# Down projection of a decoder layer as seven Strassen block products instead of one blocked matmul

## The edit

The operand f (512 tokens x 2816) is kept whole in float32 as f_nat, and w_down is loaded as four raw blocks of 1408 x 512. Both are taken as 2x2 blocks, and seven block products are formed, each over 256 tokens, 11 row blocks and 512 columns, in six pieces (five of two row blocks, one of one). For each piece ScalarE makes the high parts of the right and the left operand and VectorE the low parts, in two buffers each. Sums and differences of weight blocks are made in place by GpSimd, sums of blocks of f by VectorE (and one set by GpSimd), piece by piece. Three products are copied out of PSUM by ScalarE; VectorE and GpSimd combine the products, apply the gate and add the residual. Cut to its core:

```diff
-DN_KTS = ((0, 4), (4, 8), (8, 12), (12, 16), (16, 20), (20, 22), (20, 22), (0, 4), (4, 8), (8, 12), (12, 16), (16, 20))
+N_DN = 42
+def dn_of(n):
+    p, c = divmod(n, 6)
+    return p, c, slice(2 * c, min(2 * c + 2, 11))
...
-        f_hi = place("f_hi", R + 0, [P, FT, S], F32R)
-        f_lo = place("f_lo", R + 44, [P, FT, S], F32R)
+        f_nat = place("f_nat", R + 0, [P, FT, S])
+        KH, HS = FT // 2, S // 2
+        dn_raw = [place(f"dn_raw{j}", at, [P, KH, HW]) for j, at in enumerate((R + 44, R + 66, 0))]
+        a_hi = [place(f"a_hi{b}", 40 + 4 * b, [P, 2, HS], F32R) for b in range(2)]
+        a_lo = [place(f"a_lo{b}", 42 + 4 * b, [P, 2, HS], F32R) for b in range(2)]
+        b_hi = [place(f"b_hi{b}", 56 + 16 * b, [P, 2, HW], F32R) for b in range(2)]
+        b_lo = [place(f"b_lo{b}", 60 + 16 * b, [P, 2, HW], F32R) for b in range(2)]
+        a_sum_parts = [place("a_sum_0", 32, [P, 8, HS]), place("a_sum_1", 48, [P, 3, HS])]
+        a_tmp = [place(f"a_tmp{b}", at, [P, 2, HS]) for b, at in enumerate((51, 53, R + 109))]
+        p_one = place("p_one", 64, [P, 2, HW])
+        p_five = place("p_five", 68, [P, 2, HW])
+        p_seven = place("p_seven", 22, [P, 2, HW])
...
+        def a_sum(c):
+            return a_sum_parts[0][:, 2 * c:2 * c + 2, :] if c < 4 else a_sum_parts[1][:, 2 * c - 8:min(2 * c - 6, 3), :]
+        def f_part(c, k_half, t_half):
+            return f_nat[:, KH * k_half + 2 * c:KH * k_half + min(2 * c + 2, KH), HS * t_half:HS * (t_half + 1)]
+        def left_of(n):
+            p, c, ks = dn_of(n)
+            kw = ks.stop - ks.start
+            return [f_part(c, 0, 0), a_sum(c), a_tmp[n % 3][:, 0:kw, :], a_tmp[n % 3][:, 0:kw, :], a_sum(c),
+                    f_part(c, 1, 1), f_part(c, 1, 0)][p]
+        def right_of(n):
+            p, c, ks = dn_of(n)
+            return dn_raw[(0, 0, 1, 2, 0, 0, 1)[p]][:, ks, :]
...
+            def load_block(j, k_half, n_half, slot=None):
+                sp.dma_start(dn_raw[j if slot is None else slot][:],
+                             a["w_down"][0][k_half * KH * P:(k_half + 1) * KH * P, n_half * HW:(n_half + 1) * HW]
+                             .rearrange("(k p) n -> p k n", p=P)).then_inc(dn_in[j], 16)
...
+                if i == 2:
+                    sp.wait_ge(x1_half, NBLK)
+                    sp.wait_ge(x1_made, NBLK)
+                    load_block(0, 0, 0)
+                if i == 3:
+                    load_block(1, 0, 1)
...
+            load_block(2, 1, 1)
...
+            sp.wait_ge(dn_split, 18)
+            load_block(3, 1, 0, slot=1)
...
+            def block_sum(c, dst, x, y, p_split):
+                ks = dn_of(c)[2]
+                if p_split is not None:
+                    pool.wait_ge(dn_split, 6 * p_split + c + 1)
+                pool.tensor_tensor(dst[:, ks, :], x[:, ks, :], y[:, ks, :], ALU.subtract).then_inc(b_summed, 1)
+            s0, s1, s2 = dn_raw
+            pool.wait_ge(dn_in[1], 32)
+            for c in range(6):
+                block_sum(c, s0, s1, s0, 0)
+            pool.wait_ge(dn_in[2], 32)
+            for c in range(6):
+                block_sum(c, s1, s2, s1, None)
+            for c in range(6):
+                pool.wait_ge(dn_split, 6 + c + 1)
+                pool.tensor_tensor(a_sum(c), a_sum(c), f_part(c, 0, 0), ALU.subtract).then_inc(b_summed, 1)
+            for c in range(6):
+                block_sum(c, s0, s2, s0, None)
+            pool.wait_ge(p_copied, 2)
+            pool.wait_ge(gate2_ready, 1)
+            for t in range(2):
+                pool.tensor_tensor(gated2[t][:], p_one[:, t, :], gate2_row[:, 0:HW], ALU.mult).then_inc(pool_seq, 1)
+            pool.wait_ge(pool_seq, 9)
+            for t in range(2):
+                pool.tensor_tensor(x1[:, t, 0:HW], x1[:, t, 0:HW], gated2[t][:], ALU.add).then_inc(pool_seq, 1)
...
+            pool.wait_ge(dn_in[3], 32)
+            for c in range(6):
+                block_sum(c, s0, s1, s0, 4)
...
+                pool.tensor_tensor(p_seven[:, t, :], p_seven[:, t, :], p_one[:, t, :], ALU.add).then_inc(pool_seq, 1)
...
+            def down(n, t):
+                p, c, ks = dn_of(n)
+                bank = (t_ps, s_ps, tile_ps, s_ps, o_ps, tile_ps, t_ps)[p][t]
+                first, last = c == 0, c == 5
+                kw, tok, s = ks.stop - ks.start, slice(t * P, (t + 1) * P), n % 2
+                for k in range(kw):
+                    pe.matmul(bank[:], a_hi[s][:, k, tok], b_hi[s][:, k, :], start=first and k == 0, stop=False)
+                    pe.matmul(bank[:], a_hi[s][:, k, tok], b_lo[s][:, k, :], start=False, stop=False)
+                    mm = pe.matmul(bank[:], a_lo[s][:, k, tok], b_hi[s][:, k, :], start=False, stop=last and k == kw - 1)
+                if last:
+                    mm.then_inc(dn_made, 1)
+                elif t == 1:
+                    mm.then_inc(dn_used, 1)
...
+                pe.wait_ge(dn_split, n + 1)
+                for t in range(2):
+                    down(n, t)
...
+            def dn_high(n):
+                p, c, ks = dn_of(n)
+                kw = ks.stop - ks.start
+                if n < 2:
+                    wait_tile_made(act, TL_GU + 41)
                 else:
+                    wait_dn_used(act, n - 2)
+                if c == 0 and p in (0, 3, 6):
+                    act.wait_ge(dn_in[{0: 0, 3: 2, 6: 3}[p]], 32)
+                if p in (1, 2, 4, 5):
+                    act.wait_ge(b_summed, {1: 0, 2: 6, 4: 18, 5: 24}[p] + c + 1)
+                act.activation(b_hi[n % 2][:, 0:kw, :], right_of(n), ACT.Copy).then_inc(dn_hi, 1)
+                if p in (1, 2, 3):
+                    act.wait_ge(a_summed, 6 * (p - 1) + c + 1)
+                if p == 5 and c == 0:
+                    wait_tile_out(act, TL_GU + 42)
+                    wait_tile_out(act, TL_GU + 43)
+                act.activation(a_hi[n % 2][:, 0:kw, :], left_of(n), ACT.Copy).then_inc(dn_hi, 1)
...
+            def copy_product(p):
+                bank, dst = {0: (t_ps, p_one), 1: (s_ps, p_five), 2: (tile_ps, p_seven)}[p]
+                for t in range(2):
+                    act.wait_ge(dn_made, 2 * p + t + 1)
+                    act.activation(dst[:, t, :], bank[t][:], ACT.Copy).then_inc(p_copied, 1)
...
+            def dn_sum(n):
+                p, c, ks = dn_of(n)
+                if p == 1:
+                    x, y, dst, op = f_part(c, 0, 1), f_part(c, 1, 1), a_sum(c), ALU.add
+                elif p == 2:
+                    x, y, dst, op = f_part(c, 0, 0), f_part(c, 0, 1), left_of(n), ALU.subtract
+                elif p == 3:
+                    dve.wait_ge(b_summed, 12 + c + 1)
+                    x, y, dst, op = f_part(c, 1, 0), a_sum(c), left_of(n), ALU.subtract
+                else:
+                    return
+                if p > 1:
+                    dve.wait_ge(dn_split, n - 2)
+                dve.tensor_tensor(dst, x, y, op).then_inc(a_summed, 1)
+            def dn_low(n):
+                p, c, ks = dn_of(n)
+                kw, s = ks.stop - ks.start, n % 2
+                dve.wait_ge(dn_hi, 2 * n + 1)
+                dve.tensor_tensor(b_lo[s][:, 0:kw, :], right_of(n), b_hi[s][:, 0:kw, :].bitcast(F32), ALU.subtract)
+                dve.wait_ge(dn_hi, 2 * n + 2)
+                dve.tensor_tensor(a_lo[s][:, 0:kw, :], left_of(n), a_hi[s][:, 0:kw, :].bitcast(F32), ALU.subtract) \
+                    .then_inc(dn_split, 1)
...
+            def after_low(n):
+                if n in (26, 27):
+                    t = n - 26
+                    dve.wait_ge(dn_made, 7 + t)
+                    dve.wait_ge(p_copied, 4)
+                    dve.wait_ge(pool_seq, 11)
+                    dve.tensor_tensor(gated2[t][:], s_ps[t][:], p_five[:, t, :], ALU.add).then_inc(dn_read, 1)
+                if n in (31, 32):
+                    t = n - 31
+                    dve.wait_ge(dn_made, 9 + t)
+                    dve.tensor_tensor(p_one[:, t, :], o_ps[t][:], p_one[:, t, :], ALU.add).then_inc(dn_read, 1)
...
+            def last_left(t):
+                dve.wait_ge(dn_made, 13 + t)
+                dve.wait_ge(x2_half, NBLK)
+                link(dve.tensor_tensor(gated2[t][:], t_ps[t][:], gate2_row[:, 0:HW], ALU.mult))
+                dve.tensor_tensor(x1[:, t, 0:HW], gated2[t][:], x1[:, t, 0:HW], ALU.add).then_inc(x2_made, 1)
+            last_left(0)
+            finish(0, 2)
+            finish(1, 3)
+            last_left(1)
+            finish(2, 0)
+            finish(3, 1)
...
```

More of the change, by code:

```diff
@@ L322, in hybrid_block @@
         gate2_row = place("gate2_row", R + 119, [P, D])
[L323 removed]
+        gfin_row = place("gfin_row", 26, [P, D])
         t_raw = [place(f"t_raw{b}", 32 + 8 * b, [P, 4, HW]) for b in range(2)]
@@ L511, in hybrid_block @@
         h2_ready = sem("h2_ready")
-        f_hi_made = sem("f_hi_made")
-        f_split = sem("f_split")
+        dn_in = x_in
+        dn_hi = sem("dn_hi")
+        dn_split = sem("dn_split")
```

(177 more changed lines are left out.)

13 lines of the change are left out of this document (5 added, 8 removed).

## The computation

```python
f_g, f_u = jnp.split(h2 @ w_gate_up[l], 2, axis=-1)
x = x + gt2 * ((jax.nn.silu(f_g) * f_u) @ w_down[l])
...
return rmsnorm(x, g_final)
```

## The kernel as it stood

| | before |
|---|---|
| median of 3 runs | 988.35 us |
| the profiled execution's own time | 987.96 us |
| span of its trace | 986.2 us |
| PE busy | 971.9 us (99%) |
| DVE busy | 494.0 us (50%) |
| ACT busy | 380.7 us (39%) |
| POOL busy | 80.2 us (8%) |
| PE's share of the chain that ended last | 95% |
| mean granted TensorE clock | 0.998 of full speed |

### Its profile

One profiled execution on the slowest core, in us unless ns is written; L12 is line 12 of the kernel. 1 busy time (PEld: TensorE's weight loads), 2 busy tenths in 40 slices (PEclk: granted clock), 3 DMA queues, 4 the chain that ended last, 5 costly groups with the idle time before them and its releaser, 6 DMA issues.

```text
span 986.2 us, 12710 instructions
## 1 busy us (share of the span) xinstructions
PE 971.9 (99%) x4937; PEld 807.2 (82%) x4937; DVE 494.0 (50%) x847; ACT 380.7 (39%) x686; POOL 80.2 (8%) x113
## 2 busy tenths in 40 slices
PE   7999999999999999999999999999999999999997
PEld 4778888878889977888788888988888888888886
DVE  4764778833458556565655555634334334321323
ACT  5355332255578666632222225432222222211322
POOL 1500000000023312100000011000000000000401
PEclk9999999999999999999999999999999999999999
DMA  8742845312223211264646651224443334232412
GB/s 329 239 125 86 265 141 166 111 44 74 87 87 87 76 33 44 66 233 139 213 138 214 245 171 43 71 79 124 142 153 113 106 106 150 86 109 83 129 43 86
DMA packets 88803, 124.18 MB, mean 126 GB/s; under 512 B 4952, under 2 KB 70069, under 8 KB 88626
## 3 DMA queue, kind: packets, MB, share of 16 engines
q1 hardware_dynamic: 88082, 117.03, 36.7%
q0 software_dynamic: 528, 6.22, 2.0%
q10 hardware_dynamic: 144, 0.26, 0.1%
HBM read 119.77 MB, written 8.45 MB: 130 GB/s over the span
## 4 chain that ended last, share of the span: by engine, by line
PE 95%; issue 2%; POOL 1%; DMA 1%; SPq 0%; DVE 0%; ACT 0%; POOLq 0%; DVEq 0%
PE tile_ps L877 19%; PE tile_ps L878 18%; PE tile_ps L879 18%; PE t_ps L1153 2%; PE o_ps L1185 2%; PE tile_ps L1336 1%; PE s_ps L1336 1%; PE t_ps L1336 1%; PE tile_ps L1335 1%; PE s_ps L1335 1%; PE t_ps L1335 1%; PE tile_ps L1334 1%; PE s_ps L1334 1%; PE t_ps L1334 1%; PE s_ps L1138 1%
## 5 line engine op out<-in xcount | busy, mean ns | idle before, releaser
L877 PE MATMUL tile_ps<-h_hi,w_hi 128*128 128x512 f32 x736 | 291.0, 395 | 0.0
L878 PE MATMUL tile_ps<-h_lo,w_hi 128*128 128x512 f32 x736 | 286.9, 390 | 0.0
L879 PE MATMUL tile_ps<-h_hi,w_lo 128*128 128x512 f32 x736 | 286.8, 390 | 0.0
L1861 DVE TENSOR_TENSOR w_lo<-w_raw,w_hi 128x2048 fp32r<-128x2048 f32 (+3 forms) x60 | 130.6, 2176 | 155.8 <-ACT w_hi L1460 154.5
L877 PEld LDWEIGHTS tile_ps<-h_hi,w_hi 128*128 128x128 f32 x736 | 138.1, 188 | 36.1 <-issue 6.9
L879 PEld LDWEIGHTS tile_ps<-h_hi,w_lo 128*128 128x128 f32 x736 | 138.2, 188 | 29.4
L878 PEld LDWEIGHTS tile_ps<-h_lo,w_hi 128*128 128x128 f32 x736 | 138.2, 188 | 27.3 <-issue 0.2
L1460 ACT ACTIVATE w_hi<-w_raw 128x2048 fp32r<-128x2048 f32 (+3 forms) x60 | 107.3, 1788 | 43.8 <-DMA w_raw<-in_w_branch_c_dram 10.8
L1858 DVE TENSOR_TENSOR t_lo<-t_raw,t_hi 128x2048 fp32r<-128x2048 f32 (+1 forms) x15 | 32.8, 2184 | 85.6 <-ACT t_hi L1458 85.5
L1458 ACT ACTIVATE t_hi<-t_raw 128x2048 fp32r<-128x2048 f32 (+1 forms) x15 | 27.0, 1799 | 81.5 <-PE s_ps L1336 53.5
L1605 ACT ACTIVATE nl<-nl,cst 128x256 f32<-128x256 f32 (+3 forms) x81 | 42.6, 527 | 29.8 <-DVE cst L2065 29.5
(11 more groups left out here) (412 smaller groups left out, 1665.6 us busy)
## 6 DMA issues: line engine op xcount, KB each, us to landing
w_raw<-in_w_in_dram SPq DMA_DIRECT2D x31, 1024.0 KB, 6.0
w_raw<-in_w_gate_up_dram SPq DMA_DIRECT2D x22, 1024.0 KB, 7.0
ada<-in_w_ada_dram SPq DMA_DIRECT2D x12, 1024.0 KB, 5.7
t_raw<-in_w_down_dram SPq DMA_DIRECT2D x10, 1024.0 KB, 5.0
row_copies<-row_flat POOLq DMA_DIRECT2D x1, 5632.0 KB, 23.0
ada<-in_w_ada_dram SPq DMA_DIRECT2D x8, 640.0 KB, 11.4
ada<-in_w_ada_dram SPq DMA_DIRECT2D x8, 512.0 KB, 4.4
ada<-in_w_ada_dram SPq DMA_DIRECT2D x8, 384.0 KB, 10.1
```

Of the source, the lines that this page charges most:

```text
L877: pe.matmul(dst[0:mw, :], wh, x_hi[:, kx, :], start=start, stop=False)
L878: pe.matmul(dst[0:mw, :], wh, x_lo[:, kx, :], start=False, stop=False)
L879: mm = pe.matmul(dst[0:mw, :], wl, x_hi[:, kx, :], start=False, stop=stop)
L1861: dve.tensor_tensor(w_lo[s][:, 0:kt, 0:n_cols], w_raw[s][:, 0:kt, 0:n_cols], w_hi[s][:, 0:kt, 0:n_cols].bitcast(F32), ALU.subtract) \
```

## Measured

The kernel now needs 5.8% more time.

The changed kernel takes 1046.43 us (median of four runs, 1044.26 to 1046.77) against 988.76 us for the kernel before in the same comparison: ratio 1.058, 95% interval 1.056 to 1.060. It is 57.7 us slower. The profiled execution took 1044.26 us, its span is 1042.1 us.

What follows compares the result with a forecast made beforehand. TensorE was taken to bound the kernel; with VectorE and GpSimd nearly taking turns, the stage was put at 163 us, 43 us more than before, and the tail 0.6 us longer on 988.35 us: 1032 us, between 1002 and 1053.

Steps and rivals of the forecast that it cites:

- the stage, 43 us longer by the forecast: Down projection's matmul stage: taken as 163 us, 43 us more than before.
- the time behind the last matmul, 0.6 us: Tail behind the down projection's last matmul: 0.6 us longer.
- Fewer matmuls: Down projection on TensorE: 462 matmuls (104.9 us) instead of 528 (119.9 us), removing 15.0 us from the path.
- GpSimd against VectorE: Down projection: the two hardly work at once on SBUF operands; about 88 and 90 us, one after the other 178 us.
- the 1044 us that it names: Kernel time if VectorE's and GpSimd's work in the new stage ran wholly one after the other, 178 us.
- The step that missed: Down projection: part of VectorE's and GpSimd's work may still overlap, so 163 us for the stage, not 178 us.
- The handover through two buffers: Down projection pieces: some 3.2 us preparation against 2.72 us matmuls; 0.48 us lost every second piece, some 17 us in all.
- the first piece of a product: Down projection: each product's first piece, behind a short piece of 1.36 us, loses about 1.8 us.
- The way to the other side: GpSimd's sums slip into VectorE's pauses, splits run ahead of TensorE, only matmuls count: 974 us; chance of faster 0.05.

## Looking back

### Why the prediction was right, and where its sizes were off

The main cause of the outcome: GpSimd's operations and VectorE's splits (its subtractions that make the low parts) both read SBUF, and they took turns, while TensorE waited for the splits. With all of GpSimd's large operations in the stage cut to one column the kernel took 997.97 us instead of 1046.43 us (in two comparisons, with 989.26 and 988.76 us for the kernel before): 48.5 us of a loss of 57.7 us. Between the two profiles the matmul stage fell from 169.0 to 127.2 us, by 41.8 us; the time behind the last matmul fell by 4.5 us, from 13.2 to 8.7 us, where GpSimd's final multiplications had held the last scaling and are gone; that part is not the collision. Cut one after the other, the 30 sums of operands are worth 30.3 us and the 22 operations that join products and apply gains 18.1 us (1046.43 to 1016.08 to 997.97 us).

- The forecast was 1032 us, between 1002 and 1053 us, with slower at 0.93; 1046.43 us lies inside, and the mechanism it named is the one that the runs show. Two terms of its sum were too small: the stage, 43 us longer by the forecast and 48.8 us longer in the profile, and the time behind the last matmul, 0.6 us against 6.8 us.
- Fewer matmuls (462 instead of 528) were counted as 15.0 us off the path. That holds for TensorE's own work alone: 7 products at 15.0 us are 104.9 us, and the stage took 169.0 us.
- GpSimd against VectorE was read from one subtraction that lost 0.51 us in an overlap of 0.65 us, and the two amounts of work, 88 us and 90 us, were added to 178 us. The stage took 169.0 us, and that 178 us come so near is in part luck: by an estimate from the rows some 10 us of this work (two weight sums, the subtractions of two pieces, part of the final gains) ran ahead of the stage or behind it, and in 13.2 us of the stage neither engine worked. By the forecast's own sum, 178 us would also give 1046 to 1047 us and not the 1044 us that it names; that this comes so near the measured time is chance, as the shorter stage and the longer end cancel.
- The step that missed came next: as part of the work might overlap, 163 us and not 178 us were taken for the stage. Little overlapped: where the two engines alternated, a sum of 2.40 us and a subtraction of 0.68 us took 2.75 us together. VectorE's 128x512 subtractions that read the kept sum of f took 1.44 us on average against 0.68 us alone. That it is the reading which collides was tried for the 30 sums: with GpSimd filling the same places with a constant twice (2.0 us for a sum of 2.4 us) the kernel took 1013.16 us in its one run, about as with sums of one column. And with the weight sums moved to VectorE, which has the fuller load, it took 1025.37 us, 21.1 us less.
- The Trainium skill, page "SBUF — State Buffer", section "Who interferes with whom", says that a VectorE instruction with two SBUF inputs contends with a GpSimd instruction that reads SBUF, not with one that only writes it, and that the port pair they share is an exclusive lock. The traces agree: 2.83 us for 0.68 us of work beside sums, 1.23 us for 1.23 us beside fills.
- The handover through two buffers (a buffer comes free, ScalarE copies, VectorE subtracts, TensorE starts) was counted as 17 us. With GpSimd out of the way the stage took 127.2 us (862.2 to 989.4 us in that run), 22.3 us above the matmuls; some 1.6 us of them are eight matmuls at the lower clock in the last product. For the first piece of a product a loss of 1.8 us was forecast; the wait is 1.75 us, and with the restart some 2.0 us are lost. Within a product two pieces take 6.02 us (TensorE's starts at 904.45 and 910.47 us in that run) where their matmuls alone are 5.44 us, 0.58 us lost where 0.48 us was forecast, and only 0.29 us of it shows as a wait: the rest goes where a stream of matmuls starts again. This term alone eats the 15 us, so the change did not pay even with the collision taken away: 1.009 times the kernel before.
- The time behind the last matmul was forecast 0.6 us longer, from no row, and became 6.8 us longer: a miss as large as that in the stage. The multiplications by the final gains wait for the last of four squares and then hold the final scaling for 5.4 us. Starting each with its own square took the time behind the last matmul from 13.2 us to 9.5 us, but 2.3 us at most off the kernel (1044.12 us), as they then collide with VectorE's last pieces and the last matmul ends 3.5 us later.
- The way to the other side, 974 us with all sums inside VectorE's pauses, did not come about: VectorE had next to no pauses while GpSimd worked without one (24.1 of 25 us busy from 910 to 935 us, its waits for GpSimd counted in).

That GpSimd's reading is the cause is shown for the 30 sums by taking it away in two ways, with fills and with one column; for the 22 other operations it is shown only that they cost, and argued from VectorE's longer durations beside them that it is by reading. The falling clock of TensorE (below) is no rival in the changed kernel: behind each of its five slow stretches, 46 matmuls and some 9 us in all above the pace of 0.227 us, TensorE waited again for VectorE, by 0.4 to 4.2 us, and VectorE had not paused for it.

### What to carry to other kernels

Before work is put on GpSimd beside VectorE, add up the durations of VectorE's operations with two SBUF operands and of GpSimd's operations that read SBUF, as if one engine did both (here 178 us, for a stage of 169.0 us); only a VectorE operation with an operand in PSUM, or a GpSimd fill, ran beside the other here. A sum of 1024 columns costs 2.4 us of that common time on GpSimd and 1.2 us on VectorE, so moving it "off" the busy engine doubled its price here. And fewer matmuls pay only if each piece's preparation, from a free buffer to the next start, is shorter than the matmuls of the piece between: here 2.98 us stood against 2.72 us.

### What was not expected of the hardware

The wait for the other engine lies inside an instruction's recorded duration: such time counts as VectorE's busy time, and no row of a subtraction names GpSimd as what it waits for. The signs are equal forms with very different durations (0.68 and 2.83 us).

TensorE's clock fell while it starved. In the changed kernel, behind a wait of 3.9 us (up to 883.51 us), matmuls of 512 columns started every 0.43 us, the lower of the two levels (1.2 GHz), until 886.66 us, and then every 0.23 us again (2.4 GHz); the granted clock of the stretch from 883.5 to 888.2 us was 0.64, and from 910 to 935 us 0.73, against 1.00 throughout this stage before (859.7 to 979.8 us). With all of GpSimd's large operations cut to one column, where the waits were 1.75 us at most until the last product, it was 1.00 up to 960 us. From 960 us to the end of the stage it was 0.94, with this in the timeline:

```profile
971.24 0.47 PE L1507 MATMUL t_ps<-b_hi,a_hi 128*128 128x512 f32 x1 [1.82 <-DVE a_lo L2530]
...
972.84 0.63 PE L1509 MATMUL t_ps<-b_hi,a_lo 128*128 128x512 f32 x1
```

From 972.01 us, behind a wait of only 1.82 us, matmuls started every 0.43 us for eight in a row, while in the changed kernel a wait of 2.01 us (up to 1010.12 us) was followed by the full pace. So the length of the one wait ahead does not tell when the clock falls; what does is not shown here.
